# Reordering the tiles beside the second half of the first attention, and moving three kinds of small work from VectorE to ScalarE

**Trace summary.** The page is one execution under the profiler, slowest core; times in us unless marked ns, Lnnn a source line. Parts: engine busy times, 40 slices in busy tenths (PEclk is TensorE's granted clock), DMA queues, the critical chain, the costliest instruction groups (busy, mean ns, idle before and its releaser), DMA issues.

```text
span 2552.0 us, 30093 instructions
## 1 busy us (share of the span) xinstructions
PE 2471.0 (97%) x11694; PEld 1972.1 (77%) x11694; DVE 1297.7 (51%) x1928; ACT 868.7 (34%) x1360; POOL 1060.2 (42%) x830
## 2 busy tenths in 40 slices
PE   8999999999999999999989999999999889999998
PEld 6877767888888888876667778888888657788886
DVE  6336687533633322584766655596127855533301
ACT  4453246322322222334444433322224453322221
POOL 4323244654544444453222235455454222544442
PEclk9999999999999999999999999999999989999999
DMA  4212122232333333221111123333331012222232
GB/s 147 69 56 77 57 74 90 93 99 91 104 99 99 96 94 99 91 74 58 58 50 44 54 71 107 97 99 96 93 105 54 28 34 71 91 99 93 94 98 78
DMA packets 62573, 209.44 MB, mean 82 GB/s; under 512 B 6880, under 2 KB 9184, under 8 KB 62304
## 3 DMA queue, kind: packets, MB, share of 16 engines
q1 hardware_dynamic: 61424, 204.11, 25.0%
q10 hardware_dynamic: 1008, 3.41, 0.4%
HBM read 205.39 MB, written 2.10 MB: 81 GB/s over the span
## 4 chain that ended last, share of the span: by engine, by line
PE 86%; DVE 10%; ACT 2%; issue 1%; DMA 0%; DVEq 0%; ACTq 0%; SPq 0%
PE ps L617 24%; PE ps L619 24%; PE ps L618 24%; DVE T L2159 1%; PE ps L638 1%; PE ps L639 1%; PE ps L640 1%; PE ps L958 1%; PE ps L734 1%; ACT A L1596 1%; PE ps L725 1%; PE ps L972 1%; PE ps L812 1%; PE ps L986 1%; PE ps L759 1%
## 5 line engine op out<-in xcount | busy, mean ns | idle before, releaser
L588 POOL TENSOR_TENSOR w_lo<-w_raw,w_hi 128x512 fp32r<-128x512 f32 (+4 forms) x822 | 1050.5, 1302 | 1453.0 <-ACT w_hi L1292 1453.0
L617 PE MATMUL ps<-H,w_hi 128*128 128x512 f32 x1880 | 754.4, 401 | 21.5 <-DVEq L1854 11.6
L619 PE MATMUL ps<-H,w_lo 128*128 128x512 f32 x1880 | 736.0, 391 | 0.0
L618 PE MATMUL ps<-H,w_hi 128*128 128x512 f32 x1880 | 735.6, 391 | 0.0
L1292 ACT CAST w_hi<-w_raw 128x1024 fp32r<-128x1024 f32 (+4 forms) x411 | 402.8, 984 | 522.0 <-DMA w_raw<-in_weights_dram 515.5
L617 PEld LDWEIGHTS ps<-H,w_hi 128*128 128x128 f32 x1880 | 355.4, 189 | 111.7 <-issue 23.0
L617 PE MATMUL ps<-split,w_hi 128*128 128x512 f32 x1034 | 410.6, 397 | 6.3 <-issue 3.1
L619 PEld LDWEIGHTS ps<-H,w_lo 128*128 128x128 f32 x1880 | 354.8, 189 | 75.1
L618 PEld LDWEIGHTS ps<-H,w_hi 128*128 128x128 f32 x1880 | 355.6, 189 | 73.6 <-issue 3.2
L619 PE MATMUL ps<-split,w_lo 128*128 128x512 f32 x1034 | 404.2, 391 | 0.0
L618 PE MATMUL ps<-split,w_hi 128*128 128x512 f32 x1034 | 403.8, 390 | 0.0
(11 more groups left out here) (407 smaller groups left out, 2395.8 us busy)
## 6 DMA issues: line engine op xcount, KB each, us to landing
w_raw<-in_weights_dram SPq DMA_DIRECT2D x323, 512.0 KB, 3.5
w_raw<-in_weights_dram SPq DMA_DIRECT2D x48, 448.0 KB, 3.2
w_raw<-in_weights_dram SPq DMA_DIRECT2D x22, 256.0 KB, 2.6
X<-in_xt_dram SPq DMA_DIRECT2D x4, 512.0 KB, 7.7
out_dram<-A SPq DMA_DIRECT2D x8, 256.0 KB, 2.1
w_raw<-in_weights_dram SPq DMA_DIRECT2D x12, 128.0 KB, 2.0
w_raw<-in_weights_dram SPq DMA_DIRECT2D x6, 192.0 KB, 2.3
A<-in_w_gates_dram ACTq DMA_DIRECT2D x1, 1024.0 KB, 4.8
```

The source lines that it names most:

```text
L588: sub = nc.gpsimd.tensor_tensor(w_lo[:, p % NS, c], w_raw[:, p % NS, c], w_hi[:, p % NS, c].bitcast(F32), ALU.subtract)
L617: mm_(ps[:, bank, :], r(wh), xh, start=(k == 0), stop=False)
L618: mm_(ps[:, bank, :], r(wh), xl, start=False, stop=False)
L619: mm = mm_(ps[:, bank, :], r(wl), xh, start=False, stop=(k == kt - 1))
```

**Starting point.**

| | before |
|---|---|
| time, median of 3 runs | 2555.41 us (2550.88 to 2556.44) |
| the profiled execution's own time | 2553.8 us |
| its span in the profile | 2552.0 us |
| TensorE (PE) matmuls busy | 2471.0 us, 97% of the span |
| TensorE weight loads (PEld, beside the matmuls) | 1972.1 us, 77% |
| VectorE (DVE) busy | 1297.7 us, 51% |
| ScalarE (ACT) busy | 868.7 us, 34% |
| GpSimd (POOL) busy | 1060.2 us, 42% |
| share of TensorE in the chain of work that ended last | 86% |

**Reference program.**

```python
def pool_mixer(u, w_pool, pool_scale):          # windows 2, 4, 8, 16
    ...
        mean = (cs - cs_lag) / jnp.minimum(pos, float(w))
        outs.append(mean - ug)
    p = jnp.stack(outs, axis=2).astype(u.dtype)
    y = jnp.einsum('bsgi,gij->bsgj', p, w_pool)
    return y.reshape(u.shape) * pool_scale

def rglru_mixer(u, conv_w, conv_b, w_rg, b_rg, w_ig, b_ig, lru_lambda):
    xc = conv_b + conv_w[0] * up[:, 0:S]
    for k in range(1, CONV_WIDTH):
        xc = xc + conv_w[k] * up[:, k:k + S]
    ...                                         # gates from xc, then the recurrence

def stick_breaking_attention(q, k, v):
    ...
        z = jnp.einsum('bqhd,bkhd->bhqk', qb, kb).astype(jnp.float32) * scale
        log_beta = jax.nn.log_sigmoid(z)
        log_keep = jnp.where(causal, jax.nn.log_sigmoid(-z), 0.0)
        after = lax.cumsum(log_keep, axis=3, reverse=True) - log_keep
        w = jnp.where(causal, jnp.exp(log_beta + after), 0.0)
        outs.append(jnp.einsum('bhqk,bkhd->bqhd', w.astype(v.dtype), vb))

    merged = (gates[:, :, 0] * jnp.einsum('bsc,cd->bsd', y_pool, w_branch[l, 0])
              + gates[:, :, 1] * jnp.einsum('bsc,cd->bsd', y_lru, w_branch[l, 1])
              + gates[:, :, 2] * jnp.einsum('bsc,cd->bsd', y_sb, w_branch[l, 2]))
```

**Patch.** The list of tiles beside the second half is put in another order: first two pooled tiles, then recurrent and pooled tiles in turn, and after every second recurrent tile two `pool_mix` tiles in a row (before: all pooled tiles, then a recurrent and a `pool_mix` tile in turn). The first `gate0` tile is put at the end of that list, ahead of the last head's output. ScalarE instead of VectorE scales the `pool_mix` tiles, computes the first tap of the convolution for all eight recurrent tiles, and copies each head's output out of PSUM. VectorE's `convolve` for the first four tiles moves from steps 12 to 15 to steps 8, 10, 12 and 14, and in the last step of a half its extra work comes after the attention's own.

```diff
-    "pool_in": (8, (8,), 128, (0, 1)), "lru_in": (8, (8,), 128, (0, 1)), "pool_mix": (8, (2,), 128, (4,)),
+    "pool_in": (8, (8,), 128, (0,) + (1,) * 7), "lru_in": (8, (8,), 128, (0,) * 7 + (1,)), "pool_mix": (8, (2,), 128, (4,)),
+def second_half():
+
+    pools, mixes = tiles_of("pool_in"), tiles_of("pool_mix")
+    order = pools[:2]
+    for t in range(8):
+        order.append(("lru_in", t))
+        order += pools[t + 2:t + 3]
+        if t in (1, 3, 5, 7):
+            order += mixes[t - 1:t + 1]
+    return order
...
-        FILL_B = ([(tile, 8) for tile in tiles_of("pool_in")]
-                  + [item for t in range(8) for item in ((("lru_in", t), 8), (("pool_mix", t), 2))])
+        FILL_B = [(tile, 2 if tile[0] == "pool_mix" else 8) for tile in second_half()]
...
             def fill_b():
-                for t in range(8):
-                    yield from units(("pool_in", t), HX)
-                for t in range(8):
-                    yield from units(("lru_in", t), HX)
-                    yield from mix_units(t)
+                for name, t in second_half():
+                    yield from mix_units(t) if name == "pool_mix" else units((name, t), HX)
+                yield from units(("gate0", 0), HX)
...
             def gated(i, x, ready, between=None):
                 for j in range(4):
-                    tile(f"gate{i}", 2 * j, HX)
+                    if i or j:
+                        tile(f"gate{i}", 2 * j, HX)
                     tile(f"gate{i}", 2 * j + 1, HX)
                     if between and j < 3:
...
+            def head_tile(n):
+                act.wait_ge(s_o, n + 1)
+                link(nc.scalar.copy(Q[:, n, :], ps[:, 7, :]))
+                act.sem_inc(s_of, 1)
...
                     if j == 3 and n >= 1:
                         act.wait_ge(s_o, n)
                     A_(WT[:, TRIK[j]:TRIK[j] + w], T[:, 2 + c % 2, 0:w], ACT.Exp).then_inc(s_w, 1)
+                    if j == 3 and c > first:
+                        head_tile(n - 1)
...
+            head_tile(3)
+
+            def mixed(t):
+
+                act.wait_ge(gemm_done, last_panel("pool_mix", t) + 1)
+                bank = USE["pool_mix", t][0][0]
+                link(A_(YP32(t) if t % 2 else SQ, ps[:, bank, :], ACT.Copy, scale=vec("pool_scale", t)))
+                act.sem_inc(bank_free[bank], 1)
+                if t % 2:
+                    link(nc.scalar.copy(YP32(t - 1), SQ))
+                    act.sem_inc(s_mixed, 1)
+
+            def first_tap(t):
+                act.wait_ge(s_u, t + 1)
+                A_(XC[:, t, :], U[:, t, PAD:], ACT.Identity, scale=vec("conv_w", 24 + t), bias=vec("conv_b", t)
+                   ).then_inc(s_tap, 1)
 
             def beside_b(s):
                 if s == 0:
-                    act.wait_ge(s_o, 4)
                     act.dma_start(GATE_W.rearrange("p a t c -> p (a t c)"), w_gates).then_inc(s_gw, 16)
                 for name, t in DONE_B.get(s - 1, []):
                     hi_to(last_panel(name, t) + 5)
+                    if name == "pool_mix":
+                        mixed(t)
+                        if t % 2:
+                            first_tap(t - 1)
+                            first_tap(t)
 
             attend(1, beside_b)
             beside_b(16)
             beside_b(17)
+            head_tile(7)
...
-            def head_tile(n):
-                dve.wait_ge(s_o, n + 1)
-                link(v.tensor_copy(Q[:, n, :], ps[:, 7, :]))
-                dve.sem_inc(s_of, 1)
...
                     if c + 1 < end:
                         keep(c + 1)
-                    beside(c - first)
+                    if c + 1 < end:
+                        beside(c - first)
                     dve.wait_ge(s_aft, c + 1)
                     link(v.tensor_tensor(T[:, 2 + c % 2, 0:w], T[:, 2 + c % 2, 0:w], ps[:, 5 + n % 2, P * j:S],
                                          ALU.subtract))
                     dve.sem_inc(s_aftf, 1)
                     dve.sem_inc(s_arg, 1)
-                    if j == 2 and c > first + 3:
-                        head_tile(n - 1)
+                beside(15)
...
-            head_tile(3)
...
-            def mixed(t):
-
-                done("pool_mix", t)
-                bank = bank_of("pool_mix", t)
-                link(v.tensor_scalar(YP32(t) if t % 2 else SQ, ps[:, bank, :], vec("pool_scale", t), None, ALU.mult))
-                dve.sem_inc(bank_free[bank], 1)
-                if t % 2:
-                    link(v.tensor_copy(YP32(t - 1), SQ))
-
             def convolve(t):
-                link(v.tensor_scalar(XC[:, t, :], U[:, t, PAD:], vec("conv_w", 24 + t), vec("conv_b", t),
-                                     ALU.mult, ALU.add))
+                dve.wait_ge(s_tap, t + 1)
                 for k in (2, 1, 0):
                     at = PAD - 3 + k
                     link(v.scalar_tensor_tensor(XC[:, t, :], U[:, t, at:at + S], vec("conv_w", 8 * k + t), XC[:, t, :],
@@ -2054,15 +2077,13 @@
                         pool(t)
                     elif name == "lru_in":
                         scaled_out("lru_in", t, U[:, t, PAD:])
-                    else:
-                        mixed(t)
-                if 12 <= s < 16:
-                    convolve(s - 12)
+                        dve.sem_inc(s_u, 1)
+                if s >= 8 and s % 2 == 0 and s < 16:
+                    convolve((s - 8) // 2)
...
-            head_tile(7)
...
             for t in range(KT):
+                dve.wait_ge(s_mixed, t // 2 + 1)
                 split(YP, t, YP32(t), s_yp)
...
                     if i == 1:
+                        dve.wait_ge(s_of, 8)
                         split(YS, 2 * j, Q[:, 2 * j, :], s_ysb)
```

More of the change, by code:

```diff
@@ L69 @@
     tiles_of("qk_a") + tiles_of("v_a") + tiles_of("qk_b") + tiles_of("v_b")
-    + tiles_of("pool_in") + [tile for t in range(8) for tile in (("lru_in", t), ("pool_mix", t))]
+    + second_half()
     + gated_order(0) + gated_order(1) + gated_order(2)
@@ L483, in build @@
             sem("after_read"), sem("arg_ready"), sem("w_ready"), sem("o_ready"), sem("o_read"))
+        s_u, s_mixed, s_tap = sem("u_ready"), sem("pool_scaled"), sem("first_tap_ready")
         s_p, s_yp, s_yl, s_ysb, s_mg = (sem("pooled_ready"), sem("y_pool_ready"), sem("y_lru_ready"),
```

**Effect.** The kernel needs nearly the same time, 0.41% more.

| | before | after |
|---|---|---|
| time, median | 2554.5 us (2550.88 to 2556.44, 5 runs) | 2564.92 us (2561.49 to 2566.22, 5 runs) |
| ratio to before | | 1.0041 (95% interval 1.0031 to 1.0052) |
| the profiled execution's own time | 2553.8 us | 2565.41 us |
| its span in the profile | 2552.0 us | 2563.6 us |

What follows compares the result with a forecast made beforehand. TensorE was taken as the limit in the second half. Pairs costing 18.3 us, less 8.6 for early waits and 0.5 at the end, gave about 9 us more: 2565 us, range 2551 to 2577.

Steps and rivals of the forecast that it cites:

- both early waits: TensorE's first two idle places in the second half (2.83 and 2.16 us) vanish with their lower clock: minus 8.6 us.
- Each pair: Two mixed tiles on bank 4: about 4.3 us idle and 1.8 for the clock; three pairs inside the attention, 18.3 us.
- The terms of this sum: Logarithm's end at 250.85 us, exponential 0.4, two casts of 1.04, scaling copy about 0.7: bank 4 free near 254.2.
- the gate tile covers one wait: At the second half's end, the gate tile covers TensorE's 3.55 us wait for the last exponential.
- the fourth pair: At the half's end it waits for a DMA and casts, about 4 us plus clock; 0.5 of 8.0 us saved.
- VectorE's relief being off the path: VectorE's relief beyond the second half's counted waits was claimed to be off the path, with no term in the sum.
- The strongest way to a faster time: ScalarE frees bank 4 early; two early waits and most of the third go, about 14 us: 2541 us; faster, chance 0.2.

**Why the prediction was right in its sum, and where it missed.**

**The main cause.** In the second half of the first attention the change puts the `pool_mix` tiles in pairs on one PSUM bank. TensorE had to wait 3.48, 3.47, 2.84 and 3.97 us (13.8 us in all) for ScalarE to empty the bank between the two tiles of a pair, and after each wait it ran on at the lower clock for a while, with matmuls of 0.63 us where they take 0.40 at the full one. Giving the second tile of each pair another bank, with nothing else altered but the waits that this bank needs, took the time from 2564.92 to 2545.82 us, from 10.4 us above the kernel before (2554.5) to 9.0 below its 2554.82 beside that run. So the rest of the change is worth 9 us, and the pairing costs 19.

Point by point:

- *TensorE limits this part, and both early waits go, with the lower clock behind them (8.6 us saved).* The waits went: of the 9.6 us that TensorE stood still in the second half before, the 5.0 us of the first two places are absent from the changed kernel's trace. The lower clock behind them was sized from one profile, at 3.6 us, from two stretches of 20 us. The stretch between them was left out, where a clock of 0.92 took another 1.6 us:

```profile
260.00:280.00 20.00, 20.00 (x82) 15.61 (x81) 16.67 (x26) 7.00 (x14) 6.86 (x6) 0.92 0.18 59
```

  But this was also the slowest of four profiles of this half, 220.0 us against 214.3 to 217.1. In the second profile of the kernel before, the wait at 285 us was 2.2 us long (2.0 in the first) and the clock stayed at 1.00. From 240 to 300 us the lower clock took 5.2 us in the first profile and 1.6 to 1.8 in the other three, 2.6 on average. With 5.1 us of waiting, what could be saved was 7.7 us on average and not 8.6.
- *Each pair costs about 4.3 us of waiting, since ScalarE reads the first tile only after the logarithm, an exponential and two casts, and 1.8 us of clock.* The order was as forecast. The terms of this sum give 254.0 us for the bank coming free and not 254.2, so 4.0 us of waiting and not 4.3. From the logarithm's end (250.02 us) to the end of the scaling (252.79) it took 2.77 us against 3.2 expected. The three waits inside the attention were 3.48, 3.47 and 2.84 us, 9.8 instead of 12.9; ahead of the third the casts took 1.34 us and not 1.97. The lower clock took 5.4 us there in the first profile (three stretches of 20 us at 0.91) and 7.0 in each of the other two, so the pairs cost 15.2 to 16.8 us and not 18.3. This is the term that was mis-sized.
- *At the end the gate tile covers one wait, but the fourth pair waits there; 0.5 us saved.* The first two held: the wait of 3.55 us for the last exponential is gone, and the fourth pair waits, with 1.79 us of it ScalarE's wait for a DMA ahead of a cast. The 0.5 us did not come: TensorE waited 3.97 and 0.88 us there (4.85), against 4.62 us of idleness before, at a clock of 0.83 in both first profiles.
- *All that lies outside this half was put at nothing, VectorE's relief being off the path.* This is the step that failed, though by little. The first half ended about 1.0 us earlier (200.9 against a mean of 201.9); no run here isolates why. The later stages, whose instructions are the same, took 1874.5 us on average in three profiles against 1870.4 in four of the kernel before and its copies, 4.1 us that the prediction did not have. TensorE waited no more there: it was idle for 52.8 to 53.8 us before and 52.3 to 54.8 after. The lower clock took more: 30.4, 32.3 and 25.4 us against 23.1 to 26.3. Extra matmuls that put off the later work of the kernel before by 8.6 and 3.4 us moved its time by 7.3 and 4.0, so a shift in time does not explain it. The ranges (1871.8 to 1876.4, and 1868.8 to 1871.7) lie side by side, and the second profile of the kernel before, at 2551.34 us, was faster than each of 22 other runs of it (2552.48 at the least). Whether these 4 us belong to the change or to the lower clock's chance stays open.

In the second half as a whole the changed kernel took 8.0 us more (means of three and of four profiles). By the rows its TensorE was idle for 5.1 us more, and the lower clock took about 4 us more; these estimates add up to 1.1 us more than was measured.

So it was partly luck that the forecast of 2565 us met the measured 2564.92, because its errors nearly cancelled: the pairs were priced 1.5 to 3 us too high, the saving about 1 us too high, the 0.5 us at the end did not come, and the first half and the later stages were left out. The direction and the place of the loss are shown by the trace and by the run with the second bank. The strongest way to a faster time, ScalarE emptying the bank early enough, for which the prediction gave 2541 us, did not come about; a second bank took the same waits away and gave 2545.82.

**What to carry to other kernels.**

When two short tiles in a row share one PSUM bank, the time from the end of the first to its being read is on TensorE's path, however idle the reading engine looks: ScalarE was busy for 35% of the span here, and TensorE waited 2.8 to 4.2 us for it at each pair. Follow the reader's own program order at that point, as the read may stand behind an exponential and two casts. And take what the lower clock costs from several profiles of a kernel, since one may show its dearest execution.

**What was not expected of the hardware.**

The same wait is not always followed by the lower clock. Behind TensorE's wait at 285 us the kernel before was granted a mean clock of 0.91 from 280 to 300 us in one execution, where the wait was 2.0 us long, and 1.00 in another, where it was 2.2. The four profiles of this half, two of them of copies that differ only later, span 5.7 us, with waits that agree within 0.4 us. In the changed kernel's three profiles the lower clock followed all twelve waits (2.8 to 4.2 us). On this the page "TensorE: Matmul & The Clock Gate" of the Trainium skill (section "What's actually happening") says that the window in which the chip judges TensorE's activity runs freely and does not start with the kernel; the two executions agree with that.

A matmul of plain float32 data with 512 columns appears as two matmuls 0.43 us apart: ten of them gave 20 records and 8.6 us.
